# Reordering the first chunk behind each norm, the memory attentions, the first loads and the last stores of a three-block transformer kernel

## What was changed

- Behind a norm, `first_chunk` (and `first_queries` for the very first chunk) opens both banks and goes tile by tile: each of the 8 tiles of the contraction is multiplied with all four groups of 128 columns before the next tile. The sums for the norm come ahead of tile 5 (tile 6 in `first_queries`). The memory queries' first unit does the same with its two groups.
- Six matmuls on a zeroed tile (`clock_raised`) run before the first data arrive.
- The order of heads in the memory attentions changes: turnings and results are further apart, and ScalarE's order follows. The last quarter (half 6) of the memory values of both layers moves from the mixer's attention into the memory attention.
- The index weights' 16 short products are put between the first products of the index queries, whose chunk comes right behind.
- The weights of one small projection are loaded ahead of the other small inputs.
- The result is stored by the sync engine's queue, in three parts.

```diff
@@ small inputs
-    [(n, k) for n, _, k in GAINS] + [(n, 1) for n, _ in HEAD_GAINS]
+    [(n, k) for n, _, k in GAINS] + [("w_alr", KT * 33)] + [(n, 1) for n, _ in HEAD_GAINS]
...
+            def first_chunk(name, src, norm, pairs=False):
+                w = next_chunk()
+                bs = [ring_bank((name, 0)), banks.begin(pe, (name, 1), (ring[0] + 1) % 4)]
+                for k in range(KT):
+                    if k % 2 == 0:
+                        norm_part(pe, norm, k // 2)
+                    if k == 5:
+                        late_sums(norm)
+                        ring[0] += 1
+                    for u in range(2):
+                        for m in range(2):
+                            col = m * 256 + u * P if pairs else (2 * u + m) * P
+                            ins = mm(PS[bs[u]][:, m * T:(m + 1) * T], w[:, k * 512 + col:k * 512 + col + P], src[k],
+                                     k == m == 0, k == KT - 1, True)
+                        if k == KT - 1:
+                            ins.then_inc(banks.filled[bs[u]], 1)
+                end_chunk()
...
@@ fm_unit (memory queries)
-                for m in range(2):
+                order = [(m, k) for k in range(KT) for m in range(2)] if norm else [(m, k) for m in range(2) for k in range(KT)]
+                for m, k in order:
...
@@ layer_memory_half
-                if n == 6:
+                if n == 5:
                     keep_back()
@@ swiglu; likewise for conv, q2 and the layers' q
-                fm(name, tiles(H, 8), 1, pairs=True, norm=f"{l}_n{nth}", between={0: lambda: late_sums(f"{l}_n{nth}")})
+                first_chunk(name, tiles(H, 8), f"{l}_n{nth}", pairs=True)
@@ memory, second block
                     logits(1)
                     query(3)
                     turned(0)
+                    turned(1)
                     logits(2)
+                    result(0)
+                    result(1)
                     logits(3)
-                    result(0)
-                    turned(1)
                     onward([0, 1])
-                    result(1)
                     turned(2)
-                    result(2)
                     turned(3)
                     onward([2, 3])
+                    result(2)
                     result(3)
                     onward([4, 5, 6, 7])
@@ memory, layers
                     logits(2)
-                    layer_memory_half(l, 7)
+                    layer_memory_half(l, 6, bank=4)
                     logits(3, bank=5)
                     turned(0)
+                    layer_memory_half(l, 7)
                     turned(1)
+                    turned(2)
                     result(0)
+                    turned(3)
+                    result(1)
                     onward([0])
-                    turned(2)
-                    result(1)
+                    result(2)
                     onward([1])
-                    turned(3)
-                    result(2)
                     result(3)
                     onward([2, 3])
...
+            def clock_raised():
+                pe.wait_ge(sem("zeros_ready"), 1)
+                for _ in range(6):
+                    pe.matmul(PS[7][:, 0:T], V[:, 0:P], V[:, 0:T], start=True, stop=True)
...
@@ layer 0: index weights and queries
-                    for t in range(2):
-                        for k in range(KT):
-                            ins = mm(PS[b][:, t * 8:t * 8 + 8], h[k][:, t * P:(t + 1) * P],
-                                     w[:, k * 512 + P:k * 512 + P + 8], k == 0, k == KT - 1)
...
+                            for k in range(KT):
+                                iq = mm(PS[b_iq][:, m * T:(m + 1) * T], w_iq[:, k * 512 + col:k * 512 + col + P], h[k],
+                                        k == 0, k == KT - 1)
+                                if u == m == 0:
+                                    t = k // 4
+                                    for j in (2 * k % KT, 2 * k % KT + 1):
+                                        ins = mm(PS[b][:, t * 8:t * 8 + 8], h[j][:, t * P:(t + 1) * P],
+                                                 w[:, j * 512 + P:j * 512 + P + 8], j == 0, j == KT - 1)
...
@@ fills in the mixers' attentions, layer 0 and layer 1
-                        for n in {0: (0, 1), 1: (2,), 5: ()}.get(i, (i + 2,)):
-                            layer_memory_half(l, n, bank=4 if n == 6 else None)
+                        for n in {0: (0, 1), 1: (2,), 2: (4,), 3: (5,)}.get(i, ()):
+                            layer_memory_half(l, n)
...
-                        if p < 7:
+                        if p < 6:
                             layer_memory_half(l, p, bank=7 if p < 2 else 4)
...
@@ ScalarE in the memory attentions of the layers: its order follows
+                    memory_softmax(name, [("exps", 0), ("exps", 1), ("exps", 2), ("turned", 0), ("exps", 3), ("values", 1),
+                                          ("turned", 1), ("turned", 2), ("out", 0), ("turned", 3), ("out", 1), ("out", 2),
+                                          ("out", 3)], lambda: memory_values(l, 1))
...
@@ loads
-            sp.dma_start(small[:, ALL_GAINS:], small_d[:, ALL_GAINS:]).then_inc(sem("small_loaded"), 16)
-            for c in range(1, PRE_SLOTS):
+            sp.dma_start(small[:, ALL_GAINS:FIRST_SMALL], small_d[:, ALL_GAINS:FIRST_SMALL]).then_inc(sem("alr_weights_loaded"), 16)
+            load(before + 1, 1, W[1][:, :])
+            sp.dma_start(small[:, FIRST_SMALL:], small_d[:, FIRST_SMALL:]).then_inc(sem("small_loaded"), 16)
+            for c in range(2, PRE_SLOTS):
...
@@ stores, now on the sync engine's queue
+            banks.wait_emptied(sp, ("l1_ffn2_down", 4))
+            sp.dma_start(out_d[:, 0:4 * T], X[:, 0:4 * T]).then_inc(sem("stored"), 16)
+            banks.wait_emptied(sp, ("l1_ffn2_down", 5))
+            sp.dma_start(second_features(out_d, 1), second_features(X, 1)).then_inc(sem("stored"), 16)
+            banks.wait_emptied(sp, ("l1_ffn2_down", 3))
+            sp.dma_start(second_features(out_d, 0), second_features(X, 0)).then_inc(sem("stored"), 16)
...
-            def store():
-                for part in (0, 2):
-                    x_part_added(pool, "l1_ffn2_down", part)
-                    cols = slice(part * 2 * T, (part + 2) * 2 * T)
-                    pool.dma_start(out_d[:, cols], X[:, cols]).then_inc(sem("stored"), 16)
```

More of the change, by code:

```diff
@@ L75 @@
 SMALL, N_SMALL = layout(
-    [(n, k) for n, _, k in GAINS] + [(n, 1) for n, _ in HEAD_GAINS]
+    [(n, k) for n, _, k in GAINS] + [("w_alr", KT * 33)] + [(n, 1) for n, _ in HEAD_GAINS]
     + [("conv_b", 2 * FT), ("conv_w0", 2 * FT), ("conv_w1", 2 * FT), ("conv_w2", 2 * FT),
-       ("b_up", 16 * E), ("w_alr", KT * 33), ("w_router", KT * E), ("w_pool", 4 * P),
+       ("b_up", 16 * E), ("w_router", KT * E), ("w_pool", 4 * P),
        ("w_lr_up", 512), ("b_router", E), ("lam", 4 * 64),
@@ L81 @@
 ALL_GAINS = SMALL["b_subln"][1]
+FIRST_SMALL = SMALL["w_alr"][1]
 CONST, N_CONST = layout([("ident", P), ("ones", P), ("block64", P), ("cumsum", P), ("later", P),
@@ L620, in next_chunk @@
                     nth = (c - moe_end) // SLOTS + loads_early[slot]
-                if c == 0:
-                    pe.wait_ge(sem("first_half_loaded"), 16)
-                else:
+                if c:
                     pe.wait_ge(loaded[slot], 16 * (nth + 1))
@@ L645, in ring_bank, with fm @@
                 return banks.begin(pe, key, b)
-            def fm(name, src, chunks, pairs=False, norm=None, between={}):
+            def first_chunk(name, src, norm, pairs=False):
[15 more added lines that the diff above has]
+                end_chunk()
+            def fm(name, src, chunks, pairs=False, between={}):
                 for c in range(chunks):
@@ L656, in fm @@
                             for k in range(KT):
[L657 to L660, removed]
                                 ins = mm(PS[b][:, m * T:(m + 1) * T], w[:, k * 512 + col:k * 512 + col + P],
@@ L673, in fm_unit @@
                 b = ring_bank((name, u)) if bank is None else banks.begin(pe, (name, u), bank)
-                for m in range(2):
+                order = [(m, k) for k in range(KT) for m in range(2)] if norm else [(m, k) for m in range(2) for k in range(KT)]
+                for m, k in order:
                     col = (2 * (u % 2) + m) * P
-                    for k in range(KT):
[L677 to L680, removed]
+                    if norm and m == 0 and k % 2 == 0:
+                        norm_part(pe, norm, k // 2)
+                    ins = mm(PS[b][:, m * T:(m + 1) * T], w[:, k * 512 + col:k * 512 + col + P],
+                             src[k], k == 0 and (m == 0 or not norm), k == KT - 1, bool(norm))
                 ins.then_inc(banks.filled[b], 1)
@@ L1157, in onward @@
                 def onward(ks):
-                    for k in ks:
-                        banks.wait_emptied(pe, (name, "out", k * P // dh))
```

(94 more changed lines are left out.)

## The computation

```python
def rmsnorm(x, g):                      # in front of every projection below
    return x * rsqrt(mean(x * x, -1) + eps) * g

def first_block(x, ...):                # hybrid mixer: linear attention + block attention, then a conv FFN
    h = rmsnorm(x, norm_mix)
    q, k, v, r, alr, qb, kb, vb, gates = split(h @ w_in)
    ...
    u = rmsnorm(x, norm_ffn) @ w_up     # conv, gating, w_down

def second_block(x, mem, ...):          # stick-breaking attention + pooling, memory attention, 32 experts (top 4)
    ...

def memory_xattn(h, m, wq, wkv, qg, kg, wo):
    q = rmsnorm_3((h @ wq).reshape(bsz, seq, M_HEADS, M_DIM), qg)
    k, v = jnp.split(m @ wkv, 2, axis=-1)
    ...
    p = jax.nn.softmax(logits, axis=-1)
    return einsum(p, v).reshape(bsz, seq, M_HEADS * M_DIM) @ wo

def third_block(x, mem, ...):
    for layer in range(2):              # layer 0: index-selected + differential attention; layer 1: band attention
        h = h + 0.5 * swiglu(rmsnorm_3(h, g), wg, wu, wd)
        h = h + mixer(rmsnorm_3(h, mix_g), ...)
        h = h + memory_xattn(rmsnorm_3(h, mg), rmsnorm_3(mem, sg), wq, wkv, qg, kg, wo)
        h = h + 0.5 * swiglu(rmsnorm_3(h, g), wg, wu, wd)
```

## The kernel as it stood

| | |
|---|---|
| time, median of 3 runs | 2992.43 us (2992.25 to 2994.75) |
| profiled execution | 2991.73 us, span 2989.8 us |
| TensorE matmul busy (PE) | 2882.4 us, 96% |
| weight load busy (PEld) | 2232.1 us, 75% |
| VectorE (DVE), ScalarE (ACT) busy | 1332.6 us, 604.7 us |
| chain that ended last | PE 83%, DMA 11%, DVE 2%, ACT 2%, issue 1% |

### Profiler output for the unedited kernel

How to read it: one execution, slowest core, us unless ns; L and a number is a source line. 1 busy time by engine, 2 the same in 40 slices (tenths; PEclk the granted TensorE clock), 3 DMA queues, 4 the chain that set the end, 5 groups by cost and what they waited for, 6 DMA issues and landing times.

```text
span 2989.8 us, 44507 instructions
## 1 busy us (share of the span) xinstructions
PE 2882.4 (96%) x18670; PEld 2232.1 (75%) x18670; DVE 1332.6 (45%) x2547; ACT 604.7 (20%) x1256; POOL 9.9 (0%) x19
## 2 busy tenths in 40 slices
PE   8999999999999999899899999999999999999999
PEld 7988999868543333343344599987899999977999
DVE  5432896522212111211121466645566665643665
ACT  2220331231211111111111210144310110153210
POOL 0000000000000000000000000000000000000000
PEclk9999999999999999999999999999999999999999
DMA  6334544334899999999999844540444444531441
GB/s 237 139 113 144 194 170 169 141 113 169 368 432 430 433 431 431 433 430 434 429 432 431 341 166 170 209 164 29 169 170 169 170 170 169 212 113 66 188 170 71
DMA packets 39978, 718.98 MB, mean 240 GB/s; under 512 B 4268, under 2 KB 4396, under 8 KB 7424
## 3 DMA queue, kind: packets, MB, share of 16 engines
q1 hardware_dynamic: 37424, 705.73, 58.9%
q0 software_dynamic: 2384, 10.76, 1.0%
HBM read 715.34 MB, written 1.12 MB: 240 GB/s over the span
## 4 chain that ended last, share of the span: by engine, by line
PE 83%; DMA 11%; DVE 2%; ACT 2%; issue 1%; SPq 0%; POOL 0%; DVEq 0%; ACTq 0%
PE ps L605 63%; DMA sb_weights<-stream 11%; PE ps L1521 9%; PE ps L1568 5%; PE ps L1443 2%; PE ps L1499 2%; PE ps L936 1%; DVE sb_x L2547 1%; PE ps L1485 0%; ACT sb_weights L1750 0%; ACT sb_k L2146 0%; PE ps L887 0%; DVE sb_h L2298 0%; DVE sb_softmax_stats L2416 0%; ACT sb_squares L1831 0%
## 5 line engine op out<-in xcount | busy, mean ns | idle before, releaser
L605 PE MATMUL ps<-sb_h,sb_weights 128*128 128x128 f32 (+1 forms) x3360 | 533.8, 314 | 16.9 <-DMA sb_weights<-stream 8.2
L605 PEld LDWEIGHTS ps<-sb_h,sb_weights 128*128 128x128 f32 x3360 | 478.9, 192 | 53.9 <-DVE sb_h L2298 11.7
L1521 PE MATMUL ps<-sb_weights,sb_k 128*64 128x512 f32 x1536 | 340.2, 595 | 15.4 <-DMA sb_weights<-stream 9.0
L2947 DVE TENSOR_TENSOR sb_v<-ps,sb_small 128x256 f32<-128x256 f32 x128 | 48.4, 420 | 656.1 <-PE ps L1485 656.1
L605 PE MATMUL ps<-sb_weights 128*128 128x256 f32 (+1 forms) x1744 | 302.0, 329 | 7.8 <-ACT sb_weights L1750 5.5
L605 PEld LDWEIGHTS ps<-sb_weights 128*128 128x128 f32 x1744 | 267.3, 191 | 34.6 <-issue 7.0
L1521 PEld LDWEIGHTS ps<-sb_weights,sb_k 128*64 128x64 f32 x1536 | 107.9, 137 | 217.1 <-issue 201.9
L605 PE MATMUL ps<-sb_v,sb_weights 128*128 128x128 f32 x2240 | 265.3, 275 | 0.0
L605 PEld LDWEIGHTS ps<-sb_v,sb_weights 128*128 128x128 f32 x2240 | 257.5, 192 | 0.0
L605 PE MATMUL ps<-sb_a,sb_weights 128*128 128x128 f32 (+1 forms) x1640 | 234.9, 300 | 1.1 <-DVE sb_a L2727 1.1
L605 PEld LDWEIGHTS ps<-sb_a,sb_weights 128*128 128x128 f32 x1640 | 216.5, 191 | 13.3 <-issue 3.5
(11 more groups left out here) (358 smaller groups left out, 3340.9 us busy)
## 6 DMA issues: line engine op xcount, KB each, us to landing
sb_weights<-stream SPq DMA_DIRECT2D x146, 2048.0 KB, 7.7
sb_weights<-stream SPq DMA_DIRECT2D x69, 4096.0 KB, 28.2
sb_a<-stream SPq DMA_DIRECT2D x23, 4096.0 KB, 27.8
sb_weights<-stream SPq DMA_DIRECT2D x6, 1024.0 KB, 22.9
sb_a<-stream SPq DMA_DIRECT2D x2, 2048.0 KB, 8.6
sb_a<-mem POOLq DMA_DIRECT2D x3, 1024.0 KB, 14.9
sb_a<-tables POOLq DMA_DIRECT2D x1, 2048.0 KB, 14.0
sb_a<-tables POOLq DMA_DIRECT2D x1, 1536.0 KB, 12.3
```

The source lines that it names most:

```text
L605: ins = pe.matmul(out, lhsT, rhs, start=start, stop=stop, skip_group_check=skip)
L1521: ins = pe.matmul(ps[own[e], :], XG[:, k * PAIR + e * LOT:k * PAIR + (e + 1) * LOT], w[e](k * 512, 512), start=k == 0, stop=k == KT - 1)
L2947: ins = dve.tensor_tensor(by_lot(z, s), by_lot(PS[TURNED[c][0]][:, :], s), bias.unsqueeze(3).broadcast_to([P, 2, 2, LOT]), ALU.add)
```

## Expected

The prediction took TensorE, busy for 96% of the span, as the bound. Its terms, 4.5 + 3 + 1.6 + 1.5 + 1 - 1 = 10.6 us saved, gave 2982 us, range 2976 to 2988.

## On the chip

New time over old: 0.9931, so faster.

| | before | after |
|---|---|---|
| time, median of 4 runs each | 2993.46 us | 2972.31 us (2971.95 to 2974.11) |
| ratio of the runs | | 0.9931, 95% interval 0.9918 to 0.9944 |
| profiled execution, span | 2989.8 us | 2970.8 us |
| PE busy, PEld busy | 2882.4, 2232.1 us | 2882.0, 2237.1 us |

What follows compares the result with a forecast made beforehand.

Steps and rivals of the forecast that it cites:

- First chunks: First chunk behind a norm: four open column groups cover most of 7.5 us of waits for scaled tiles; 4.5 us saved.
- the wait for the first pair stays: First chunk behind a norm: 7 us of work per tile pair against VectorE's 2 leaves only the first pair's wait.
- The prediction's fear that waits return in the next chunk: Chunk after a norm's first: waits return for VectorE's combined operands; with both holes fully open and fills unplaced, about 2995 us.
- Second block's memory attention: Second block's memory attention: the new order of turning and results saves 3 us.
- The fill that was moved: Layers 0 and 1: memory values moved from mixer into memory attention; holes open, gaps get filled, together 1 us worse.
- The hole in layer 0: Layer 0's mixer: taking away 3.60 us of memory values opens a hole of 4 us before VectorE's probabilities.
- Short matmuls spread: Index weights: 32 short matmuls of 3.87 us spread between wide ones hide some weight loads; 1 us saved.
- Start: Start of the kernel: matmuls on zeros ahead of the data take over the slow stretch; 1.6 us saved.
- End: End of the kernel: a smaller last store on another queue saves about 1.5 us.

## Looking back

### Why the direction was right and the size wrong

The prediction said faster, by 10.6 us to 2982, at best 2976; the kernel took 2972.3. The main cause of the outcome is the order in which the first chunk behind each norm is multiplied: put alone into the kernel before it took 9.8 us off (2992.94 to 2983.18 us, ratio 0.9967, 0.9954 to 0.9979), and with it taken out of the changed kernel the time rose by 8.9 us. The next largest is the new order of the second block's memory attention, 4.9 us by stage.

- **First chunks, forecast 4.5 us, measured 9.2: the step that failed most.** That a wider first step hides the wait was right: with four column groups open, TensorE has work while VectorE scales the next pair of tiles. The prediction said that the wait for the first pair stays, and cut the 7.5 us of waits in the matmul rows to 4.5. But no first pair was waited for: all seven waits in first chunks were for the third or the fourth pair, and all of them went, 6.5 us in the matmul rows. The eighth, 0.96 us, is at the entry of the expert stage and stayed. Its working had a slip as well: by the loop a pair feeds 16 records instead of 4, not 32 instead of 8, so 3.5 us of work and not 7 stand against VectorE's 2, still enough.
- **Waits were sized too low.** The matmul rows show too little of a wait and the weight loads' rows somewhat too much: at layer 0's mixer 0.63 us and 1.55 us stood for the 1.28 us that the stage lost. At three of the five norms the second wait is not in the matmul rows at all. And at layer 0's first norm the waits were followed by 3.41 us at a granted clock of 0.5, which cost some 1.7 us more and is gone; it was there in both traces with the old order and in none of the six with the new one.
- **What that order costs.** It asks for the norm's sums 8 records later. At the convolution, where TensorE had not waited for tiles, VectorE's operands for the next chunk come 1.7 us later, TensorE waits 0.53 us for them, and the stage got 0.75 us longer. The prediction's fear that waits return in the next chunk came true there only; at layer 0's first norm TensorE waits 0.83 us for the sums themselves.
- **Second block's memory attention, forecast 3 us, measured 4.9.** All of its four waits on ScalarE's copies went (3.9 us in the matmul rows). Each had cost about 0.24 us more than its row: rows that follow one another without a wait overlap by 0.17 us, which a wait takes away, and the row behind a wait is 0.07 us longer (32 records in 7.14 us, 7.07 without). With all memory attentions and their fills put back, this stage took 4.87 us more again.
- **The fill that was moved, forecast 1 us lost over both layers, measured 1.3 us gained in the profiled run.** The hole in layer 0 came as forecast, 3.83 us. By itself it cost nothing, as VectorE is behind there (busy for 3.72 of 4 us in the hole) and the fill had stood in its wait; but the granted clock fell to 0.5 behind the hole. That cost 1.3 us in this trace, where it fell for 3.41 us, and 2.4, 2.7 and 2.9 us in three others with the same fills, where it fell for 6.83 us, so over both layers the move is between 1.3 us gained and 0.3 us lost. In layer 1 the waits grew by 1.0 us only and the mixer got 2.6 us shorter. Both memory attentions took in 3.4 us more work each in the same 46.2 us. The step that failed is the price of the holes: 4 and 2 us of them were set against gaps that the moved work would fill, and the clock behind them was put at nothing. With the fills put back and the new order kept, layer 0's memory attention got only 1.25 us shorter: the order alone closes that much of its gaps, the fill the rest.
- **Short matmuls spread, forecast 1 us by hidden weight loads, measured 1.7 us by another cause.** Spreading hides nothing: the stage takes 13.94 us spread and 13.93 in a row at full clock. What it avoids is the stretch at half clock behind the row, which came in two of three traces with the row and makes the stage 15.6 us.
- **Start, forecast 1.6 us, measured 0.1 us lost in the profiled run.** The matmuls on zeros end 2.69 us before the data are used; the granted clock falls to 0.5 for 3.41 us, and the first chunk runs into it. With 13 of them in place of 6 the pause is gone, the clock holds, and the projection behind the chunk comes 1.64 us earlier. That the zeros can take over the slow stretch was right, the pause was overlooked; whether six are enough was luck, as the clock fell behind three of five pauses. The first matmul on data came between 7.6 and 8.6 us in the eight traces, which hides as much.
- **End, forecast 1.5 us, measured 2.1.** From the start of the last sum to the end of the span it was 5.6 us and is 3.5: the last store is issued 0.72 instead of 0.99 us behind that start, and the span ends 2.8 instead of 4.6 us after its issue. Only 0.5 us of that is an earlier landing (2.4 instead of 2.9 us after the issue), the rest lies between the landing and the end. No run took the smaller store and the other queue apart, nor the order of the small loads, for which nothing had been forecast.

### What to carry to other kernels

Where TensorE waits for an operand that comes in pieces, let each piece feed as many open accumulations as there are banks for; and size such waits from stage lengths, with the matmuls' idle time as too low and the weight loads' as too high a figure. A pause, or a row of very short matmuls, can cost twice: by itself, and by the half clock behind it, so look at the granted clock behind every hole that a change closes or opens. Judge a moved fill place by place: by the stages it saved 2.6 us in layer 1, while in layer 0 putting it back saved 2.6 us (1.34 in the mixer, 1.25 in the memory attention). Moving it in layer 1 alone should therefore be better than either, by an estimate some 2.6 us, but no run did that.

### What the runs showed of the hardware

The granted clock of TensorE fell to 0.5, 1.2 GHz, behind short pauses: for 3.41 us behind pauses of 2.69, 2.10 and 2.17 us at the start, behind two waits of 1.22 and 1.51 us within 6 us, and once behind a single wait of 1.98 us; behind the hole of 3.83 us for 3.41 us in one trace and 6.83 us in three. It is not sure to: the same wait of 1.98 us in the other layer, and pauses of 1.23 and 1.34 us between the zeros and the data in two other runs, were followed by no fall. It also fell without any pause, behind 32 records of 8 columns in a row, in two of three traces. The first matmuls of an execution are slow too: the 12 records on zeros at the start took 4.63 us, 0.39 each, the 48 behind the 13 matmuls on zeros 10.52 us, 0.22 each. The clock column of the profile reads 1.00 in that first stretch, so there only the records' lengths speak. The Trainium skill, page "TensorE: Matmul & The Clock Gate", section "Part 1: The HAM clock gate (the "warmup" mystery)", says that "the default state is throttled, and activity releases the throttle", and that where the change of clock falls varies from run to run. The traces agree with both: the first records are the slow ones, and the 12 records on zeros took between 4.25 and 5.49 us in the five traces that have them, as the change came sooner or later.
